# Two heads' latent keys in one product, and raw rows transposed ahead of the last norm

### What is the reference?

```python
def mla_mixer(c_q, c_kv, k_rope, q_norm, w_qb, kv_norm, w_kvb, cos, sin, idx, valid):
    ...
    kv = (rms_norm(c_kv, kv_norm) @ w_kvb).reshape(B, L, MLA_HEADS, MLA_NOPE + MLA_V)
    k_nope, v = kv[..., :MLA_NOPE], kv[..., MLA_NOPE:]
...
def rmsnorm(x, gain):
    xf = x.astype(jnp.float32)
    y = xf * lax.rsqrt(jnp.mean(xf * xf, axis=-1, keepdims=True) + EPS)
    return (y * gain.astype(jnp.float32)).astype(x.dtype)
...
        x = x + mix @ w_out[l]
        h2 = rmsnorm(x, norm_mlp[l])
        x = x + jnp.square(jax.nn.relu(h2 @ w_up[l])) @ w_down[l]
    return x
```

### Which lines change?

Latent keys: one product for two heads with 128 weight columns, so 128 output rows; ScalarE copies head one from PSUM's lower 64 partitions and head two from its upper 64. Last norm: the rows of X are transposed without the inverse root, four tiles ahead of the last quarter of the second output product, four in the middle of the first up product. As relu(r z) squared is r squared times relu(z) squared for a positive r, the square of each row's inverse root r is applied in the last residual instead.

```diff
--- before.py
+++ after.py
@@ -510,9 +510,9 @@
                 if k in arrivals:
                     freed(pe, arrivals.pop(k))
 
-            def transposes_of(src, name_of, gain_tiles=KD, meta=None, turn_of=lambda k: ident):
-
-                for k in range(gain_tiles):
+            def transposes_of(src, name_of, meta=None, turn_of=lambda k: ident, ks=range(KD)):
+
+                for k in ks:
                     name = name_of(k)
                     ps = opened(name)
                     at = 0
@@ -524,16 +524,18 @@
                     closed(last, name)
                     arrivals[k] = name
 
-            def feature_product(name, cols, ps, acts=hT):
+            def feature_product(name, cols, ps, acts=hT, ahead_of={}):
 
                 w = [half.rearrange("p (k n) -> p k n", k=KD) for half in split(name)]
                 for k in range(KD):
+                    if k in ahead_of:
+                        ahead_of[k]()
                     need(k)
                     last = three(ps, [h[:, k, :] for h in w], [acts[:, s, k, cols] for s in range(2)],
                                  k == 0, k == KD - 1)
                 return last
 
-            def token_products(unit, tiles, acts, width=512):
+            def token_products(unit, tiles, acts, width=512, amid=None):
 
                 for job, cols in tiles:
                     opened(job)
@@ -551,6 +553,8 @@
                         piece_used[name] = tiles[-1][0]
                     else:
                         done_with(name, last)
+                    if j == 2 and amid:
+                        amid()
 
             def scores(g):
                 for n, (h, c) in enumerate(g["maps"]):
@@ -683,7 +687,6 @@
 
                 u0, u1, wv = whole("mla.0"), whole("mla.1"), whole("mla.2")
                 wq = [w.rearrange("p (h k n) -> p h k n", k=2, n=P) for w in (u0, u1[:, 0:2 * 2 * P])]
-                wk = u1[:, 2 * 2 * P:].rearrange("p (h n) -> p h n", h=MH)
                 cn = one["cnT"].rearrange("p (c n) -> p c n", c=3)
                 pe.wait_ge(sem("lat_norm"), 3)
                 for h in heads:
@@ -691,8 +694,10 @@
                     for k in range(2):
                         last = mm(ps[:, 0:SEQ], wq[h // 4][:, h % 4, k, :], cn[:, k, real], start=(k == 0), stop=(k == 1))
                     closed(last, f"mq_{h}")
-                    ps = opened(f"mk_{h}")
-                    closed(mm(ps[0:64, 0:ALL], wk[:, h, :], cn[:, 2, :], start=True, stop=True), f"mk_{h}")
+                h = heads[0]
+                ps = opened(f"mk_{h}")
+                both_heads = u1[:, 2 * 2 * P + 64 * h:2 * 2 * P + 64 * h + P]
+                closed(mm(ps[:, 0:ALL], both_heads, cn[:, 2, :], start=True, stop=True), f"mk_{h}")
 
             def latent_values():
 
@@ -747,7 +752,7 @@
 
             def mla_heads():
                 freed(pe, f"mq_{MH - 1}")
-                freed(pe, f"mk_{MH - 1}")
+                freed(pe, f"mk_{MH - 2}")
                 freed(pe, "mv_1")
                 pe.wait_ge(sem("krot"), 1)
 
@@ -844,8 +849,8 @@
             turn[0], turn[1] = 0, 8
             norm_turn("norm3", 1, two["Xn"].rearrange("p (t n) -> p t n", t=TT))
 
-            def two_tokens(uname, tag, acts=hT):
-                token_products(uname, [(f"{tag}_{t}", tiles2[t]) for t in range(TT)], acts)
+            def two_tokens(uname, tag, acts=hT, amid=None):
+                token_products(uname, [(f"{tag}_{t}", tiles2[t]) for t in range(TT)], acts, amid=amid)
 
             def small_products():
 
@@ -1101,16 +1106,23 @@
             mix = dn["Vb"].rearrange("p (t n) -> p t n", t=TT)
             pe.wait_ge(sem("mix"), 4)
             transposes_of(mix, lambda k: f"mixT_{k}")
-            for n in range(2):
-                two_tokens(f"out2_{n}", f"o2_{n}", mixT)
-
-            norm_turn("norm4", 1, dn["Vb"].rearrange("p (t n) -> p t n", t=TT))
-            turn[0], turn[1] = 0, 4
+            def rows_turned(nh):
+
+                for t in range(TT):
+                    freed(pe, f"o2_{nh}_{t}")
+                transposes_of(X, lambda k: f"norm4_{k}", ks=range(4 * nh, 4 * nh + 4))
+
+            two_tokens("out2_0", "o2_0", mixT)
+            two_tokens("out2_1", "o2_1", mixT, lambda: rows_turned(0))
+            late_rows = {4: lambda: rows_turned(1)}
             for n in range(8):
                 for j in (2 * n, 2 * n + 1):
                     name = f"up_{j}"
                     ps = opened(name)
-                    done_with(f"up2.{2 * j}", feature_product(f"up2.{2 * j}", tok, ps[:, 0:SEQ]))
+                    done_with(f"up2.{2 * j}", feature_product(f"up2.{2 * j}", tok, ps[:, 0:SEQ],
+                                                              ahead_of=late_rows if j == 0 else {}))
+                    if j == 0:
+                        turn[0], turn[1] = 0, 4
                     closed(feature_product(f"up2.{2 * j + 1}", tok, ps[:, SEQ:2 * SEQ]), name)
                     piece_used[f"up2.{2 * j + 1}"] = name
                 if n >= 1:
@@ -1313,8 +1325,10 @@
                 for h in heads:
                     full(act, f"mq_{h}")
                     signal(A(qT[0:64, h, :], bank_of(f"mq_{h}")[0:64, 0:SEQ], ACT.Copy), "q_nope")
-                    full(act, f"mk_{h}")
-                    release(A(kT[0:64, h, :], bank_of(f"mk_{h}")[0:64, 0:ALL], ACT.Copy), f"mk_{h}")
+                name = f"mk_{heads[0]}"
+                full(act, name)
+                signal(A(kT[0:64, heads[0], :], bank_of(name)[0:64, 0:ALL], ACT.Copy), "k_nope")
+                release(A(kT[0:64, heads[1], :], bank_of(name)[64:P, 0:ALL], ACT.Copy), name)
 
             def latent_values():
                 for t, rows in ((-1, META), (0, P), (1, P)):
@@ -1529,9 +1543,8 @@
             turned_out(lambda k: f"onT_{k}", onT, SEQ)
             turned_out(lambda k: f"odT_{k}", odT, SEQ, lambda k: par("dn_out"))
             turned_out(lambda k: f"mixT_{k}", mixT, SEQ)
+            turned_out(lambda k: f"norm4_{k}", hT, SEQ, lambda k: par("norm_mlp")[:, k:k + 1])
             half_sums("sq4", lambda t, nh: f"o2_{nh}_{t}", dn["Vb"].rearrange("p (t n) -> p t n", t=TT))
-            second_tile("4", dn["Vb"].rearrange("p (t n) -> p t n", t=TT))
-            turned_out(lambda k: f"norm4_{k}", hT, SEQ, lambda k: par("norm_mlp")[:, k:k + 1])
             for j in range(FT2 // 2):
                 name = f"up_{j}"
                 full(act, name)
@@ -2270,10 +2283,20 @@
                     freed(dve, name)
                     signal(V_.tensor_tensor(mix[:, t, s_], mix[:, t, s_], tmp[:, t, s_], ALU.add), "mix")
             turned_rest(lambda k: f"mixT_{k}", mixT, SEQ)
-            residual([(t, nh, f"o2_{nh}_{t}") for nh in range(2) for t in range(TT)])
-            norm_rows("norm4", dn["Vb"].rearrange("p (t n) -> p t n", t=TT), "sq4")
-            turned_rest(lambda k: f"norm4_{k}", hT, SEQ, lambda k: par("norm_mlp")[:, k:k + 1])
-            residual([(t, nh, f"d2_{t}_{nh}") for t in range(TT) for nh in range(2)])
+            for nh in range(2):
+                residual([(t, nh, f"o2_{nh}_{t}") for t in range(TT)], nh == 0)
+                turned_rest(lambda k: f"norm4_{k}", hT, SEQ, lambda k: par("norm_mlp")[:, k:k + 1], range(4 * nh, 4 * nh + 4))
+            dve.wait_ge(sem("sq4"), 2 * TT)
+            link(V_.tensor_tensor(st[:, 0:2], st[:, 0:2], st[:, 2:4], ALU.add))
+            inv_rms(st[:, 4:6], st[:, 0:2], D, st[:, 6:8], st[:, 8:10])
+            link(V_.tensor_tensor(st[:, 10:12], st[:, 4:6], st[:, 4:6], ALU.mult))
+            for t in range(TT):
+                for nh in range(2):
+                    name = f"d2_{t}_{nh}"
+                    full(dve, name)
+                    xs = X[:, t, 512 * nh:512 * nh + 512]
+                    release(V_.scalar_tensor_tensor(out=xs, in0=bank_of(name), scalar=st[:, 10 + t:11 + t], in1=xs,
+                                                    op0=ALU.mult, op1=ALU.add), name)
 
 
 def shape_constants():
```

### What does the profiler show before the change?

The page is one execution under the profiler, slowest core; times in us unless marked ns, Lnnn a source line. Parts: engine busy times, 40 slices in busy tenths (PEclk is TensorE's granted clock), DMA queues, the critical chain, the costliest instruction groups (busy, mean ns, idle before and its releaser), DMA issues. The chain is left out here.

```text
span 1001.2 us, 17392 instructions
## 1 busy us (share of the span) xinstructions
PE 931.7 (93%) x6836; PEld 826.8 (83%) x6836; DVE 610.0 (61%) x1288; ACT 465.6 (47%) x906; POOL 153.6 (15%) x111
## 2 busy tenths in 40 slices
PE   4999897999999969989699999898999979999998
PEld 2997686999999959879688888897888779999996
DVE  4557656556445577459877977626756656544553
ACT  5454545535444455363334674353453445444441
POOL 2000000000000014001775314000000004222321
PEclk9999998999999989999799999999999989999999
DMA  8540332564566434363432201202546436555451
GB/s 307 166 138 1 114 118 85 169 209 164 175 193 209 156 105 139 135 252 113 162 127 86 64 13 43 86 3 85 176 160 193 146 124 207 193 190 168 169 189 42
DMA packets 38677, 139.60 MB, mean 139 GB/s; under 512 B 4330, under 2 KB 4586, under 8 KB 38596
## 3 DMA queue, kind: packets, MB, share of 16 engines
q1 hardware_dynamic: 37184, 134.17, 39.8%
q10 hardware_dynamic: 884, 2.49, 0.7%
q0 software_dynamic: 528, 1.84, 0.6%
HBM read 137.39 MB, written 1.08 MB: 138 GB/s over the span
## 5 line engine op out<-in xcount | busy, mean ns | idle before, releaser
L1642 DVE TENSOR_TENSOR parts<-raw,parts 128x1024 fp32r<-128x1024 f32 (+1 forms) x227 | 291.1, 1319 | 170.5 <-ACT parts L1166 169.2
L1166 ACT ACTIVATE parts<-raw 128x1024 fp32r<-128x1024 f32 (+1 forms) x227 | 229.8, 1048 | 114.9 <-PE psum L504 104.9
L502 PE MATMUL psum<-hT,parts 128*128 128x256 f32 (+1 forms) x928 | 265.5, 286 | 10.2 <-DVE scr L2052 9.4
L503 PE MATMUL psum<-hT,parts 128*128 128x256 f32 (+1 forms) x928 | 264.1, 285 | 0.0
L504 PE MATMUL psum<-hT,parts 128*128 128x256 f32 (+1 forms) x928 | 262.3, 283 | 0.0
L502 PEld LDWEIGHTS psum<-hT,parts 128*128 128x128 f32 x928 | 176.6, 190 | 13.3 <-DVE scr L2052 9.6
L504 PEld LDWEIGHTS psum<-hT,parts 128*128 128x128 f32 x928 | 177.6, 191 | 0.0
L503 PEld LDWEIGHTS psum<-hT,parts 128*128 128x128 f32 x928 | 176.9, 191 | 0.5
L502 PE MATMUL psum<-parts,arena_r 128*128 128x512 f32 x344 | 137.1, 399 | 3.6 <-issue 3.0
L504 PE MATMUL psum<-parts,arena_r 128*128 128x512 f32 x344 | 136.5, 397 | 0.0
L503 PE MATMUL psum<-parts,arena_r 128*128 128x512 f32 x344 | 136.4, 396 | 0.0
(11 more groups left out here) (293 smaller groups left out, 1158.4 us busy)
## 6 DMA issues: line engine op xcount, KB each, us to landing
raw<-weights SPq DMA_DIRECT2D x247, 512.0 KB, 4.2
raw<-weights SPq DMA_DIRECT2D x4, 384.0 KB, 7.9
X<-x SPq DMA_DIRECT2D x2, 512.0 KB, 6.4
out<-X SPq DMA_DIRECT2D x2, 512.0 KB, 2.6
arena<-lines POOLq DMA_DIRECT2D x1, 768.0 KB, 10.3
cbuf<-consts ACTq DMA_DIRECT2D x1, 561.0 KB, 5.3
arena<-lines POOLq DMA_DIRECT2D x1, 544.0 KB, 7.6
arena<-params ACTq DMA_DIRECT2D x1, 512.0 KB, 9.0
```

The source lines that it names most:

```text
L502: mm(ps, a, c, start=start, stop=False)
L503: mm(ps, a, d, start=False, stop=False)
L1166: signal(A(split_slot(name)[0], whole_piece, ACT.Copy), "first_parts")
L1642: signal(V_.tensor_tensor(second, whole_piece, first.bitcast(F32), ALU.subtract), "split_vector")
```

### What were the times without the change?

| what | before |
|---|---|
| time, median of 3 | 999.0 us |
| profiled execution, time / span | 1003.03 us / 1001.2 us |
| TensorE busy | 931.7 us (93%) |
| VectorE busy | 610.0 us (61%) |
| ScalarE busy | 465.6 us (47%) |
| TensorE busy in 805.8 to 818.0 us of the span | 6.90 of 12.20 us |
| mean granted TensorE clock in that stretch | 0.72 |
| TensorE busy in 818.0 to 830.0 us | 12.00 of 12.00 us |

### What happened to the run time?

About level: a run takes 0.39% less time than it did.

The changed kernel takes 995.45 us (median of 7 runs, 994.36 to 996.6), the kernel before on the same chip 998.9 us (7 runs, 997.38 to 999.48). The ratio is 0.9961 with a 95% interval of 0.9947 to 0.9975: 3.5 to 3.9 us faster, 5.7 us were forecast, and 995.45 lies inside the forecast range.

A forecast was written before the change was run, and what follows sets the result against it. TensorE, busy 93% of the span, was taken to bound the kernel. From 999.0 us, 4.9 for the last norm and 0.8 for the latent keys came off: 993.3 us, range 990.5 to 996.5.

The forecast's parts named there:

- The last norm: Before the last feed-forward stage: inverse root leaves TensorE's path, first up_0 product through at about 814.3 instead of 819.21 us, 4.9 us saved.
- wait some 2 us in two places: At the late transposes and up_0: TensorE expected to wait for VectorE's weight pieces, two 0.7 us additions and 0.43 us copies.
- The transposes' pace: Ahead of up_0: 16 transposes took 3.65 us against 1.97 in the mixing stage; the long idle halves their pace.
- the root and the square sums hold up no weight piece: Four square sums and root move under matmuls, where splitting has slack; if they delay up2 pieces, end about 1002 us.
- The latent keys: First attention's heads: three of six products of about 0.5 us left out, fewer banks taken; 0.8 us saved.
- a wait of 2.03 us: In the latent heads: mq_2 would no longer wait 2.03 us for a rope result, as fewer banks are taken.

### Why was the prediction right, and where it was not?

**The main cause.** The kernel is 3.5 to 3.9 us faster because TensorE no longer waits for the last norm's inverse root; the merged keys give none of it that can be measured. Before, it idled 5.30 us after the output product and then transposed at half the clock, 3.65 us for 16 transposes. With raw rows transposed, the idle is gone and the clock stays full. From the output product to the end of the fourth up product the trace is 5.16 us shorter. With the change of the last norm alone the kernel took 993.26 and, measured again, 995.0 us, ratios to before of 0.9955 and 0.9960; with the merged keys alone it took 1000.82 us against 999.33, a ratio of 1.0016.

**The last norm was forecast at 4.9 us and gave 5.2 us in the trace, by luck: two errors cancel.** The forecast had TensorE wait some 2 us in two places, for VectorE's queue. It waited 0.24 and 0.60 us. VectorE had copied the early tiles while TensorE still worked on the output product, and had made the weight piece by 806.3 us, when that product had ended at 806.0; so its two additions began at 806.24 us, hardly later than the product's end. The stretch that ends with the first up product was 6.10 us shorter. Then 0.94 us were given back in a way that the forecast did not see: the second job of up products (up_1) shares PSUM bank 0 with the first (up_0), since up_0 takes its bank before the turn of banks is reset, and TensorE waits 0.69 us for ScalarE's relu. With up_1 in bank 1 this stretch took 8.55 us instead of 9.50, so the shared bank accounts for all of it.

**The transposes' pace was read rightly.** The forecast took 3.65 us against 1.97 us in the mixing stage as the price of the long idle. The granted clock says the same: 0.50 in the transposes before, 1.00 in a variant with all 16 transposes in a row right behind the product, where they took 2.06 us. The Trainium skill, "TensorE: Matmul & The Clock Gate", section "What's actually happening", says that "the default state is throttled, and activity releases the throttle"; by that rule an idle TensorE pays twice, and the trace agrees: 5.30 us of idle and some 1.6 us of slow transposes (3.65 less 2.06).

**That the root and the square sums hold up no weight piece was right.** They moved under the up products, and from the end of up_1 to the last matmul of the up and down products the trace takes 168.99 us in both kernels. The new residual, with its scaling, costs nothing that shows: the trace goes on for 4.28 us after that matmul, and for 4.22 us before the change.

**The latent keys were forecast at 0.8 us, and this is the step that failed.** The forecast had two heads' keys in one product leave out three products and remove a wait of 2.03 us, and counted what the heads' stretch gains by it as time. The size came, but not in the forecast's way, and it was not time. The stretch is 0.85 us shorter (42.64 against 43.49 us). TensorE has 3.8 us less work in it, and its idle time there rises from 3.43 to 6.36 us, 5.8 us of which end with VectorE: the 2.03 us of waiting moved to the products behind, and more came. The granted clock over the stretch was 0.96 before and 1.00 after. One variant with merged keys had 0.96 there, and its stretch took 43.51 us, no less than before, so the 0.85 us may be the clock's and not the products'. With the keys alone the kernel was not faster (ratio 1.0016, 1.0002 to 1.0030), and both changes (995.27 us) and the norm alone (995.0 us) can't be told apart on one chip. In the traces the stretch behind the heads takes back what they gained against the norm alone, by slower matmuls at a lower granted clock (0.89 against 1.00 in 124 to 140 us): 63.10 us with both changes, 61.0 us with the norm alone. Why the clock is lower there stays open: the kernel before, with unmerged keys, has 0.89 there as well, and no run isolates the cause. The sign of the keys' net effect stays open within about 1.5 us.

**The sum.** 5.7 us were forecast, 5.2 of them were there in the trace and 3.5 to 3.9 us in time, the interval reaching from 2.5 to 5.3. The forecast was too high by the keys' 0.8 us. The other 1.3 to 1.7 us between trace and time are not explained. The norm alone shows such a gap as well in its second measurement (995.0 against 998.56 us), so the keys need not be its cause. The start of the second block, which no edit touches, was 2.5 us longer at a lower clock in three of the four traces with both changes. With a single trace of the kernel before, it can't be said how much of this is in the medians.

### What carries over to other kernels?

A norm ahead of a product need not stand on the path: where all that follows can carry a positive factor of the row to the end, transpose and multiply the raw rows and scale the result. Spreading the transposes among the products is then hardly needed: with banks that don't collide, it gave 6.12 us in the trace, and all transposes right after the product 5.85. And whenever a job is opened ahead of a reset of the bank turn, count which bank the next one gets. Work taken from TensorE in a stretch where it waits for VectorE becomes mostly idle time: of 3.8 us here, 0.85 us came off the stretch and none off the measured time.

### What did the runs show of the hardware?

The granted clock differs between programs in stretches of the same code, by more than small changes are worth. The start of the second block has the same matmuls and the same idle time of 7.65 us in all eight traces, and took 53.96 to 54.36 us in five and 56.82 to 56.90 us in three. It goes with the program: two traces of one program differ by less than 0.1 us here. In the long one the granted clock fell to 0.50 at 388.7 us for 3.4 us, when TensorE had been busy without a gap since 369.2 us, and at the full clock since 375 us, at last with matmuls of 64 and 128 columns. Rows of TensorE's timeline in the changed kernel, at 389 us and 3.5 us later:

```profile
389.07 0.63 PE L503 MATMUL psum<-parts,hT 128*128 128x512 f32 x1
389.50 0.63 PE L504 MATMUL psum<-parts,hT 128*128 128x512 f32 x1
...
392.55 0.40 PE L503 MATMUL psum<-parts,hT 128*128 128x512 f32 x1
392.78 0.40 PE L504 MATMUL psum<-parts,hT 128*128 128x512 f32 x1
```

They start 0.43 us apart, then 0.23 us, and no idle stands ahead of them; in the kernel with the norm alone the same products run 0.23 us apart from their second matmul on. The Trainium skill, "TensorE: Matmul & The Clock Gate", section "Wait — 56ns, not 53.3ns?", gives 426.7 ns and 215.7 ns from start to start at 512 columns for the two levels of 1.2 and 2.4 GHz; the trace agrees with the first and has 0.23 us for the second.

A copy by ScalarE from PSUM's upper 64 partitions to the lower 64 of SBUF took 0.40 us, from the lower half 0.38 us (64x272). A product of 128 output rows took as long as one of 64: 0.62 against 0.67 us for its two matmuls.
